# Addresses of the weights and of the linears' operands, modulo 512 bytes

## The chip, the core and the metric

The kernel runs on one core of one Trainium2 chip. The metric is the time of one execution on the device in microseconds (us); the profile is of one such execution. A change of less than 0.2%, about 5 us, can't be told from none by such measurements.

## What is computed

Two transformer-like blocks in float32, one after the other, on 256 tokens of width 1024. The first has a feed-forward network, a mixer (attention with forget gates beside a gated delta rule), attention to 256 memory tokens, and a second feed-forward network. The second is run twice (two layers), each time with a feed-forward network, a mixer (a short convolution beside a state-space scan), another feed-forward network and a gated projection. Nearly all the work is in matrix products with weights that are each used once:

```python
def swiglu(x, w_gate, w_up, w_down):            # D_MODEL = 1024, D_FF = 2816; six of these
    return (jax.nn.silu(x @ w_gate) * (x @ w_up)) @ w_down

def second_block(x, p, ...):
    for i in range(DEPTH_2):                    # 2
        h = h + 0.5 * swiglu_2(rmsnorm(h, ffn1_norm[i]), ffn1_wg[i], ffn1_wu[i], ffn1_wd[i])
        h = h + hybrid_mixer_2(rmsnorm(h, mix_norm[i]), w_in[i], ...)
        h = h + 0.5 * swiglu_2(rmsnorm(h, ffn2_norm[i]), ffn2_wg[i], ffn2_wu[i], ffn2_wd[i])
        gate = jax.nn.sigmoid(rmsnorm(h, ple_norm[i]) @ ple_w_gate[i])
        h = h + gate * (p[i] @ ple_w_proj[i])
    return rmsnorm(h, final_norm)
```

## The kernel before

The program is written out by hand for each engine; the method `order` lays down one plan of steps, and each engine's program walks through that plan. Semaphore counts order the engines against each other.

A linear is computed with its weights as the stationary operand and the activations, features on the partitions and 256 tokens along the free dimension, as the moving one. Weights come in chunks of 128 x 1024 float32 (512 KB): SyncE loads a chunk into one of four `w_raw` buffers, ScalarE rounds it to `w_hi` (line 2139), VectorE subtracts to get `w_lo` (line 1432), each with four buffers. An activation operand is a `Split`: a `hi` and a `lo` tensor of [128, tiles, 256]. In `tile` each 128 x 128 block of weights then takes three matmuls of 256 columns: `w_hi` with `x.hi`, `w_hi` with `x.lo`, `w_lo` with `x.hi`, all added in one `acc` bank. Each of the three loads its own stationary block (a `LDWEIGHTS`, row PEld in the profile); so while one matmul streams its 256 columns, the next block of 128 columns is loaded. A chunk makes 24 matmuls of this kind. For three linears (`tokens_out`) the weights are the moving operand, with 512 columns.

The operands are: `xn`, the normed input of most linears; `f1_hidden`, `f2_hidden`, `g10_hidden`, `g20_hidden`, `g11_hidden`, `g21_hidden`, between gate/up and down in the six feed-forward networks (in the profile f_hidden and g_hidden, without their numbers); `memn`, `mixed` and `mem_o` in the first block; `m20_sc_in`, `m20_yn`, `m20_merged` and the same of `m21` in the mixers of the second; `ple0_xn`, `ple0_px` and those of `ple1` in the gated projections.

Tensors in SBUF stand one behind the other in the order in which they are allocated, each at a multiple of 32 bytes of its partition. All chunks, blocks and tiles begin at multiples of 512 bytes from the start of their tensor, so the address of an operand minus that of the weights, modulo 512, is the same for all matmuls of a linear. Below it is called the distance. Before, all weight buffers begin at 32 modulo 512.

Of the kernel before, what the change touches and what calls it, by code (L numbers as in the profile page):

```python
# [6 lines left out]
F32 = mybir.dt.float32  # L7
F32R = mybir.dt.float32r
# [5 lines left out]
P = 128  # L14
# [11 lines left out]
CE = 1024  # L26
# [2 lines left out]
NORM_PAUSE = 5  # L29
RMS_DELAY = 8  # L30
RAW, SPLIT = 4, 4


CONSTS = ["ident", "tri", "ones", "later", "tri64", "later64", "strict64",
# [41 lines left out]
class Done:  # L76
# [5 lines left out]
    def __init__(self, sem, unit=1):  # L82
        self.sem, self.unit, self.n, self.at = sem, unit, 0, {}
# [143 lines left out]
class Split:  # L227


    def __init__(self, k, name, tiles, stack=None, width=T):  # L230
        self.hi = k.sb(name + "_hi", [P, tiles, width], F32R, stack)
        self.lo = k.sb(name + "_lo", [P, tiles, width], F32R, stack)
        self.tag, self.ready = name, [None] * tiles
        self.rms_pending = False

# [13 lines left out]
class Kernel:  # L249


    def __init__(self, nc, ctx, ap):
        self.nc, self.ctx, self.ap = nc, ctx, ap
        self.pe = Done(self.sem("tensor_done"))
        self.dve = Done(self.sem("vector_done"))
        self.act = Done(self.sem("scalar_done"))
        acc = [ctx.enter_context(nc.psum_tensor(f"acc{i}", [P, 4 * T], F32)) for i in range(2)]
        small = [ctx.enter_context(nc.psum_tensor(f"small{i}", [P, 512], F32)) for i in range(4)]
        self.acc = Ring("acc", [b[:, :] for b in acc])
        self.small = Ring("small", [b[:, :] for b in small])  # L260
        self.h = self.sb("h", [P, KT, T])
        self.h_tok = [None] * KT
        self.consts = self.sb("consts_sb", [P, len(CONSTS), P])
        self.params = self.sb("params_sb", [P, N_PARAMS])
        self.sq = self.sb("squares", [P, 4, T])
        self.rms_rows = Ring("rms_rows", [self.sb(f"rms_rows{i}", [P, T])[:, :] for i in range(4)])
        self.rms_cols = Ring("rms_cols", [self.sb(f"rms_cols{i}", [P, 2])[:, :] for i in range(4)])
        self.tmp = Ring("tmp", [self.sb(f"tmp{i}", [P, 4 * T])[:, :] for i in range(2)])
        self.xn = Split(self, "xn", KT)
        self.eps, self.one = self.sb("eps", [P, 1]), self.sb("one", [P, 1])  # L270
        self.raw = [self.sb(f"w_raw{i}", [P, CE]) for i in range(RAW)]
        self.w_hi = [self.sb(f"w_hi{i}", [P, CE], F32R) for i in range(SPLIT)]
        self.w_lo = [self.sb(f"w_lo{i}", [P, CE], F32R) for i in range(SPLIT)]
        self.landed = {}
        self.plan, self.deferred, self.counts = [], [], {}
        self.at = 0

    def sb(self, name, shape, dtype=F32, stack=None):
        return (stack or self.ctx).enter_context(self.nc.sbuf_tensor(name, shape, dtype))

    def sem(self, name):
        return self.ctx.enter_context(self.nc.semaphore(name))
# [203 lines left out]
    def hybrid_mixer(self, mem):  # L486
        with ExitStack() as scope:
            sb = lambda n, s, st=scope: self.sb("m1_" + n, s, F32, st)
            mem.x = Split(self, "memn", KT, scope)
            m = self.m1 = Scope()  # L490
            m.mem = mem
            m.q, m.k = sb("fq", [P, 4, T]), sb("fk", [P, 4, T])
            m.v = sb("fv", [P, 2, 512])
            m.ls, m.ls_tmp = sb("ls", [P, 2, 8]), sb("ls_tmp", [P, 2, 8])
            m.F, m.neg_ls = sb("fox_F", [P, 2, FOX_H]), sb("fox_neg_ls", [P, 4, P])
            m.stat = sb("fox_stat", [P, FOX_H, 6])
# [2095 lines left out]
```

## Time and profile before

| what | value |
|---|---|
| median of 3 runs | 2438.5 us (2434.12 to 2438.85) |
| the profiled execution | 2437.99 us, span 2435.6 us |
| mean granted TensorE clock | 0.969 |
| TensorE busy: matmuls, weight loads | 2278.2 us, 2223.5 us |
| VectorE, ScalarE busy | 1600.2 us, 1195.6 us |
| DMA queue of the weights | 48.4% of 16 engines, 373.69 MB |

The span goes from the first to the last instruction. Busy time counts an engine as busy while any of its instructions runs; matmuls overlap, so the time that one adds is the distance between two starts, not the length of its record. PE are the matmuls, PEld the loads of the stationary operand, DVE is VectorE, ACT is ScalarE.

### The profile page before, as it was taken

How to read it: one execution, taken by the hardware profiler on the slowest of the kernel's cores; microseconds unless marked ns; L12 is line 12 of the kernel's file. 1: busy time of each engine (PE TensorE's matmuls, PEld its weight loads, DVE VectorE, ACT ScalarE, POOL GpSimd, SP SyncE). 2: the span in 40 equal slices, each digit the busy share in tenths (PEclk: the TensorE clock that was granted, in tenths of full speed). 3: DMA queues.
4: the chain of work that ended last, by engine and by line, in shares of the span. 5: the costliest groups of instructions: out<-in, count | busy, mean ns of one | idle time of the engine just before them, and what ended most of it. 6: DMA issues, size and time to landing. Idle time of an engine off the chain costs nothing.

```text
span 2435.6 us, 42627 instructions
## 1 busy us (share of the span) xinstructions
PE 2278.2 (94%) x18610; PEld 2223.5 (91%) x18610; DVE 1600.2 (66%) x2250; ACT 1195.6 (49%) x1521; POOL 6.1 (0%) x12
## 2 busy tenths in 40 slices
PE   7998889888998999998998999999999989999997
PEld 7998789687998999998998999999999889899996
DVE  6655775465664665577777666576557787766655
ACT  5444533354544444555556544455454455654443
POOL 0000000000000000000000000000000000000000
PEclk9998899898999999999999999999999999999998
DMA  7653422243565465454344555555645543455652
GB/s 215 200 187 117 120 88 70 69 139 104 182 199 165 148 199 186 146 171 147 113 142 153 186 185 187 173 163 185 198 148 166 155 129 120 150 182 173 194 183 87
DMA packets 261673, 379.21 MB, mean 156 GB/s; under 512 B 11536, under 2 KB 146704, under 8 KB 261360
## 3 DMA queue, kind: packets, MB, share of 16 engines
q1 hardware_dynamic: 260880, 373.69, 48.4%
q8 instruction: 145, 2.38, 0.4%
q0 software_dynamic: 608, 2.82, 0.3%
q14 instruction: 40, 0.33, 0.0%
HBM read 375.42 MB, written 1.05 MB: 155 GB/s over the span
## 4 chain that ended last, share of the span: by engine, by line
PE 69%; DVE 20%; ACT 8%; issue 2%; DMA 1%; ACTq 0%; SPq 0%; DVEq 0%
PE acc L1026 62%; DVE w_lo L1432 7%; PE small L1026 6%; ACT w_hi L2139 2%; ACT squares L2160 1%; DVE m_x L1524 1%; DVE squares L1452 1%; DVE m_decay L2028 1%; DVE m_bc L1524 1%; ACT xn_hi L2152 1%; DVE m_conv_out L1524 1%; DVE m_conv_in L1876 0%; DMA w_raw<-w_in_dram 0%; DVE h L1485 0%; ACT m_x L2197 0%
## 5 line engine op out<-in xcount | busy, mean ns | idle before, releaser
L1432 DVE TENSOR_TENSOR w_lo<-w_raw,w_hi 128x1024 fp32r<-128x1024 f32 x708 | 852.7, 1223 | 527.2 <-ACT w_hi L2139 526.4
L1026 PE MATMUL acc<-xn_hi,w_hi 128*128 128x256 f32 x3648 | 1049.0, 288 | 52.6 <-DVE w_lo L1432 43.4
L1026 PE MATMUL acc<-xn_lo,w_hi 128*128 128x256 f32 x3648 | 1028.9, 282 | 0.0
L1026 PE MATMUL acc<-xn_hi,w_lo 128*128 128x256 f32 x3648 | 1027.8, 282 | 0.0
L2139 ACT CAST w_hi<-w_raw 128x1024 fp32r<-128x1024 f32 x708 | 724.1, 1046 | 469.0 <-PE acc L1026 451.2
L1026 PEld LDWEIGHTS acc<-xn_hi,w_hi 128*128 128x128 f32 x3648 | 703.0, 193 | 63.1 <-DVE w_lo L1432 47.7
L1026 PEld LDWEIGHTS acc<-xn_lo,w_hi 128*128 128x128 f32 x3648 | 705.4, 193 | 3.4 <-issue 2.7
L1026 PEld LDWEIGHTS acc<-xn_hi,w_lo 128*128 128x128 f32 x3648 | 701.8, 192 | 0.0
L1026 PE MATMUL acc<-g_hidden_hi,w_lo 128*128 128x256 f32 x704 | 199.3, 283 | 0.0
L1026 PE MATMUL acc<-g_hidden_hi,w_hi 128*128 128x256 f32 x704 | 199.3, 283 | 0.0
L1026 PE MATMUL acc<-g_hidden_lo,w_hi 128*128 128x256 f32 x704 | 199.3, 283 | 0.0
L1026 PEld LDWEIGHTS acc<-g_hidden_lo,w_hi 128*128 128x128 f32 x704 | 134.0, 190 | 0.0
L1026 PEld LDWEIGHTS acc<-g_hidden_hi,w_lo 128*128 128x128 f32 x704 | 133.9, 190 | 0.0
L1026 PEld LDWEIGHTS acc<-g_hidden_hi,w_hi 128*128 128x128 f32 x704 | 133.9, 190 | 0.0
L2188 ACT ACTIVATE tmp<-tmp 128x512 f32<-128x512 f32 x66 | 41.7, 632 | 145.9 <-DVE tmp L1503 145.9
L1026 PE MATMUL acc<-f_hidden_hi,w_hi 128*128 128x256 f32 x352 | 99.6, 283 | 0.0
L1026 PE MATMUL acc<-f_hidden_hi,w_lo 128*128 128x256 f32 x352 | 99.6, 283 | 0.0
L1026 PE MATMUL acc<-f_hidden_lo,w_hi 128*128 128x256 f32 x352 | 99.6, 283 | 0.0
L1026 PE MATMUL acc<-m_yn_hi,w_hi 128*128 128x256 f32 x256 | 73.0, 285 | 6.5 <-DVE w_lo L1432 6.5
L1026 PE MATMUL acc<-m_yn_hi,w_lo 128*128 128x256 f32 x256 | 71.7, 280 | 0.0
L1026 PE MATMUL acc<-m_yn_lo,w_hi 128*128 128x256 f32 x256 | 71.5, 279 | 0.0
L1026 PEld LDWEIGHTS acc<-f_hidden_hi,w_lo 128*128 128x128 f32 x352 | 67.6, 192 | 0.0
(368 smaller groups left out, 3037.2 us busy)
## 6 DMA issues: line engine op xcount, KB each, us to landing
w_raw<-w_in_dram SPq DMA_DIRECT2D x188, 512.0 KB, 3.8
w_raw<-ffn_wg_dram SPq DMA_DIRECT2D x88, 512.0 KB, 4.7
w_raw<-ffn_wu_dram SPq DMA_DIRECT2D x88, 512.0 KB, 4.0
w_raw<-ffn_wd_dram SPq DMA_DIRECT2D x88, 512.0 KB, 3.9
w_raw<-ffn_w_gate_dram SPq DMA_DIRECT2D x44, 512.0 KB, 4.8
w_raw<-ffn_w_up_dram SPq DMA_DIRECT2D x44, 512.0 KB, 4.5
w_raw<-ffn_w_down_dram SPq DMA_DIRECT2D x44, 512.0 KB, 3.8
w_raw<-m_w_out_dram SPq DMA_DIRECT2D x32, 512.0 KB, 4.3
```

Source lines behind the costliest of these rows:

```text
L1026: return e.matmul(out, lhs, rhs, start=start, stop=True, skip_group_check=True)
L1432: e.tensor_tensor(lo, k.raw_view(i), hi.bitcast(F32), SUB).then_inc(dve.inc("w_lo", i), 1)
L1452: e.tensor_tensor(sq[:, 0:2, :], sq[:, 0:2, :], sq[:, 2:4, :], ADD).then_inc(dve.inc(), 1)
L1524: e.scalar_tensor_tensor(out=c.dst[:, i, :], in0=c.src[:, i, n:n + T], scalar=k.param(c.weight, c.n_tiles * n + c.tile0 + i), in1=c.dst[:, ...
L2028: e.tensor_scalar(blk(st.m.buf, n), blk(bank.buf, n), s.neg_cum[:, st.i, h:h + 1], 0.0, ADD, MIN).then_inc(dve.inc("ss_decay", s.L, st.n), 1)
L2139: e.copy(k.w_hi[i % SPLIT][:, 0:c.nk * c.nc], k.raw_view(i)).then_inc(act.inc("w_hi", i), 1)
L2152: e.activation(s.x.hi[:, i, :], s.src[:, i, :], ACT.Copy, scale=k.param(s.gain, i)).then_inc(act.inc("xn_hi", s.n, i), 1)
L2160: e.activation(k.sq[:, :, :], s.src, ACT.Square).then_inc(act.inc("squares", s.n), 1)
L2188: e.activation(g, g, ACT.Silu).then_inc(act.inc("hidden_silu", name, b), 1)
```

## The change

`sb` takes two more arguments and places a tensor at a chosen address modulo `line`, with a filler tensor ahead of it where needed. Weights are placed at multiples of 512 bytes; each named operand begins at its number in `OPERAND_AT` modulo 512, which is then its distance to the weights; tensors without a number begin at multiples of 64 bytes. No tensor changes its size, and no engine's instructions change in number or order.

```diff
+BANK = 512
+OPERAND_AT = {"xn": 32, "f1_hidden": 96, "f2_hidden": 160, "g10_hidden": 224, "g20_hidden": 288, "g11_hidden": 352,
+              "g21_hidden": 416, "ple0_xn": 192, "ple1_xn": 128, "m20_yn": 480, "m21_yn": 448, "m20_merged": 384,
+              "m21_merged": 320, "m20_sc_in": 192, "m21_sc_in": 416, "memn": 224, "mixed": 352, "mem_o": 160}
...
-        self.hi = k.sb(name + "_hi", [P, tiles, width], F32R, stack)
-        self.lo = k.sb(name + "_lo", [P, tiles, width], F32R, stack)
+        at = OPERAND_AT.get(name, 0)
+        self.hi = k.sb(name + "_hi", [P, tiles, width], F32R, stack, BANK, at)
+        self.lo = k.sb(name + "_lo", [P, tiles, width], F32R, stack, BANK, at)
...
-        self.w_hi = [self.sb(f"w_hi{i}", [P, CE], F32R) for i in range(SPLIT)]
-        self.w_lo = [self.sb(f"w_lo{i}", [P, CE], F32R) for i in range(SPLIT)]
+        self.w_hi = [self.sb(f"w_hi{i}", [P, CE], F32R, None, BANK) for i in range(SPLIT)]
+        self.w_lo = [self.sb(f"w_lo{i}", [P, CE], F32R, None, BANK) for i in range(SPLIT)]
...
-    def sb(self, name, shape, dtype=F32, stack=None):
-        return (stack or self.ctx).enter_context(self.nc.sbuf_tensor(name, shape, dtype))
+    def sb(self, name, shape, dtype=F32, stack=None, line=64, at=0):
+
+        stack = stack or self.ctx
+        begin = -(-self.nc.sbuf_base // 32) * 32
+        if (at - begin) % line:
+            stack.enter_context(self.nc.sbuf_tensor(name + "_gap", [P, (at - begin) % line // 4], F32))
+        return stack.enter_context(self.nc.sbuf_tensor(name, shape, dtype))
```

The distances that follow from the order of allocation, in bytes:

| operand | before | after |
|---|---|---|
| `xn` | 448 | 32 |
| `f1_hidden`, `f2_hidden` | 0, 0 | 96, 160 |
| `g10_hidden`, `g20_hidden`, `g11_hidden`, `g21_hidden` | 0 each | 224, 288, 352, 416 |
| `memn`, `mixed`, `mem_o` | 0, 192, 0 | 224, 352, 160 |
| `m20_sc_in`, `m21_sc_in` | 384, 384 | 192, 416 |
| `m20_yn`, `m21_yn` | 64, 64 | 480, 448 |
| `m20_merged`, `m21_merged` | 64, 64 | 384, 320 |
| `ple0_xn`, `ple1_xn` | 0, 0 | 192, 128 |
| `ple0_px`, `ple1_px` | 0, 0 | 0, 0 |

Before, the weights and all these operands begin 32 bytes past a multiple of 64. After, the weights begin at a multiple of 64, and so do the operands whose distance is one.

## Rows read from the trace of the kernel before

**Rows 1.** Page, parts 1 and 4: busy time; chain by engine, by line.

```profile
PE 2278.2 (94%) x18610; PEld 2223.5 (91%) x18610; DVE 1600.2 (66%) x2250; ACT 1195.6 (49%) x1521; POOL 6.1 (0%) x12
...
PE 69%; DVE 20%; ACT 8%; issue 2%; DMA 1%; ACTq 0%; SPq 0%; DVEq 0%
PE acc L1026 62%; DVE w_lo L1432 7%; PE small L1026 6%; ACT w_hi L2139 2%; ACT squares L2160 1%; DVE m_x L1524 1%; DVE squares L1452 1%; DVE m_decay L2028 1%; DVE m_bc L1524 1%; ACT xn_hi L2152 1%; DVE m_conv_out L1524 1%; DVE m_conv_in L1876 0%; DMA w_raw<-w_in_dram 0%; DVE h L1485 0%; ACT m_x L2197 0%
```

**Rows 2.** Page, part 5, linears: count behind x, then busy us, mean ns.

```profile
L1026 PE MATMUL acc<-xn_hi,w_hi 128*128 128x256 f32 x3648 | 1049.0, 288 | 52.6 <-DVE w_lo L1432 43.4
...
L1026 PE MATMUL acc<-g_hidden_hi,w_hi 128*128 128x256 f32 x704 | 199.3, 283 | 0.0
...
L1026 PE MATMUL acc<-f_hidden_hi,w_hi 128*128 128x256 f32 x352 | 99.6, 283 | 0.0
```

**Rows 3.** Stretches: width; busy us (count): PE, PEld, DVE, ACT, POOL; clock, DMA.

```profile
640.00:710.00 70.00, 70.00 (x620) 70.00 (x620) 47.68 (x53) 33.24 (x38) 0.00 (x0) 1.00 0.63 199
1400.00:1500.00 100.00, 100.00 (x851) 100.00 (x850) 66.49 (x72) 46.72 (x55) 0.00 (x0) 1.00 0.59 185
730.00:780.00 50.00, 50.00 (x419) 50.00 (x419) 22.09 (x20) 20.31 (x23) 0.00 (x0) 1.00 0.59 184
1330.00:1356.00 26.00, 26.00 (x232) 26.00 (x231) 16.76 (x15) 12.33 (x13) 0.00 (x0) 1.00 0.57 194
2140.00:2168.00 28.00, 28.00 (x240) 28.00 (x239) 17.09 (x17) 12.81 (x13) 0.00 (x0) 1.00 0.56 189
484.00:497.00 13.00, 13.00 (x113) 13.00 (x112) 5.70 (x6) 7.50 (x10) 0.00 (x0) 1.00 0.52 163
570.00:580.00 10.00, 10.00 (x86) 10.00 (x85) 4.27 (x6) 6.17 (x9) 0.00 (x0) 1.00 0.52 157
2408.00:2416.00 8.00, 8.00 (x69) 8.00 (x69) 6.22 (x9) 3.63 (x5) 0.00 (x0) 1.00 0.00 0
998.50:1003.00 4.50, 4.50 (x43) 4.50 (x42) 0.76 (x1) 0.80 (x1) 0.00 (x0) 1.00 0.89 306
```

**Rows 4.** TensorE's timeline in a stretch with `sc_in`: start us, length us.

```profile
1241.77 0.28 PE L1026 MATMUL acc<-m_sc_in_hi,w_hi 128*128 128x256 f32 x1
...
1243.08 0.29 PE L1026 MATMUL acc<-m_sc_in_hi,w_lo 128*128 128x256 f32 x1
```

**Rows 5.** Chain, longest pieces in order of time: start, length us, count.

```profile
27.37 176.25 PE acc L1026 x1524
...
806.53 177.34 PE acc L1026 x1524
...
1325.76 48.98 PE acc L1026 x432
1389.93 180.68 PE acc L1026 x1524
...
2203.55 182.83 PE acc L1026 x1524
```

**Rows 6.** Shares of the chain by line in 205:335, 985:1220, 1255:1306, 1795:2031, 2066:2121.

```profile
by line: PE acc L1026 25.8%; PE small L1026 18.7%; DVE m_conv_out L1524 9.8%; DVE w_lo L1432 7.4%; issue 4.6%; ACT w_hi L2139 3.7%; ACT m_conv_out L2197 3.0%; DVE m_conv_in L1546 2.8%; DVE h L1485 1.9%; PE small L1163 1.5%; ACT squares L216
...
by line: PE acc L1026 22.1%; DVE w_lo L1432 20.1%; ACT w_hi L2139 8.1%; issue 7.5%; DVE m_decay L2028 4.1%; DVE m_bc L1524 4.1%; DVE m_x L1524 4.1%; PE small L1026 3.7%; DVE m_conv_in L1876 2.5%; DVE m_decay L2036 2.0%; ACT m_x L2197 1.9%; 
...
by line: PE acc L1026 37.4%; DVE w_lo L1432 13.7%; DVE tmp L1970 6.3%; ACT w_hi L2139 6.2%; DVE m_x L1963 4.8%; DVE tmp L1959 4.5%; ACT squares L2160 4.2%; ACT tmp L2389 4.2%; issue 3.0%; DVE squares L1452 2.8%; DVE m_yn_lo L1975 2.7%; ACT 
...
by line: DVE w_lo L1432 23.0%; ACT w_hi L2139 9.0%; issue 8.5%; DVE m_x L1524 8.1%; PE acc L1026 7.2%; DMA w_raw<-w_in_dram 4.9%; DVE m_decay L2028 4.1%; DVE m_bc L1524 4.0%; PE small L1026 4.0%; DVE m_conv_in L1876 2.5%; ACT m_x L2197 2.4%
...
by line: PE acc L1026 34.7%; DVE w_lo L1432 16.8%; DVE tmp L1959 6.2%; DVE tmp L1970 5.8%; ACT w_hi L2139 5.7%; DVE m_x L1963 4.5%; ACT squares L2160 3.9%; ACT tmp L2389 3.9%; issue 2.8%; DVE rms_rows L1467 2.6%; DVE squares L1452 2.6%; DVE
```

**Rows 7.** VectorE groups, shapes kept apart: count, busy us, mean ns.

```profile
L1432 DVE TENSOR_TENSOR w_lo<-w_raw,w_hi 128x1024 fp32r<-128x1024 f32 x708 | 852.7, 1223 | 527.2 <-ACT w_hi L2139 526.4
L1508 DVE TENSOR_TENSOR tmp<-tmp 128x512 f32<-128x512 f32 x66 | 45.7, 693 | 6.9
...
L1511 DVE TENSOR_TENSOR g_hidden_lo<-tmp,g_hidden_hi 128x512 fp32r<-128x512 f32 x44 | 30.5, 693 | 30.2 <-ACT g_hidden_hi L2190 30.2
```

## Prediction

> **What bounds the kernel now.** I read the page first. TensorE is busy for 94% of the span and the chain that ended last lies on it for 69%, 62% in the matmuls of line 1026 that write `acc`, the linears [rows 1]. So what counts is how many of these there are and how far one starts behind the other. The busy groups give the count: 3 x 3648 with `xn`, 3 x (704 + 352) with the hidden operands of the six feed-forward networks; every other operand has 256 or fewer of each kind [rows 2]. Their "mean ns" (282 to 288) is no price: it is the length of one record, and the records overlap.
>
> The price is the distance between starts, the pitch. A window in which TensorE is busy throughout gives it: width over the number of matmuls, after taking off the 2.4 or so that were still in flight at its left edge (0.28 us each, at about 0.117). At a granted clock of 1.00, its 2.4 GHz level, in every row, the pitches are [rows 3]:
> - `xn`, 448 bytes from the weights modulo 512: 70.00/(620 - 2.4) = 113.3 ns in one stretch, 100.00/(851 - 2.4) = 117.8 in another. Same instructions, same addresses: two levels, each held for a whole stage.
> - hidden operands, distance 0: 50.00/(419 - 2.4) = 120.0; `mem_o` and `ple_xn`, also at 0, 119.6 and 120.1.
> - `yn`, distance 64: 113.2 in layer 0, 117.8 in layer 1. `mixed`, distance 192: 117.5.
> - `sc_in`, distance 384: eleven pitches from 1241.77 to 1243.08, 119.1 [rows 4].
>
> `mem_o` is used in the halved blocks of `w_o`'s kind, the hidden operands in column blocks as `yn` is, and `ple_xn` is made by the same pre-norm as `xn`; so neither the loops nor the producer explains the 120, and distance does, as far as five distances can tell. The feed-forward networks lie on the chain whole: their six chain pieces of 1524 matmuls are each 996 of gate/up and all 528 of down, 996 x 113.3 + 528 x 120 = 176.2 against 176.25 for the first network [rows 5].
>
> Outside the feed-forward networks the linears are mostly hidden. In the mixers' stretches the chain is on these matmuls for 25.8% of 130 us, 22.1% of 235, 37.4% of 51, 7.2% of 236 and 34.7% of 55 [rows 6]; the rest is the split of the weights on VectorE and ScalarE, the convolutions and the waits for them. That is 33.5 + 51.9 + 19.1 + 17.0 + 19.1 = 141 us, with some 18 more I put for the memory attention, 159 us: about 1370 matmuls with `xn` at 115.6, against 6 x 996 = 5976 in gate/up.
>
> **The change part by part.** No instruction is added, removed or moved on any engine, no wait and no DMA changes. Only addresses do: the weights go from 32 to 0 past a multiple of 512, and each operand gets a distance of its own.
>
> VectorE and ScalarE first, since their operands move too (the split's input from 0 to 192 bytes of its first output). The subtraction that makes `w_lo` takes 1223 ns, with its inputs 0 apart; 512 elements take 693 ns with both inputs in `tmp`, 0 apart, and the same 693 with `tmp` and a hidden operand, 64 apart [rows 7]. I price this at nothing: the bound on both sides is the last digit, 1 ns of 708 splits, 0.7 us.
>
> TensorE is the whole sum. For the pitch at each of the new distances no row of before exists: `xn` goes to 32, the feed-forward operands to 96, 160, 224, 288, 352 and 416, none of which occurs. The nearest rows bound it: 113.3 below, 120.0 above. The narrow matmuls with `xn` as the stationary operand, 43 - 2.4 in 4.50 us, run at about 111 with 32 columns to stream instead of 256 [rows 3], so a load of 128 columns alone keeps TensorE that long and `xn` has no more than 2 ns left to gain below 113.3. It has 6.7 ns to lose up to the 120.0 of distance 0. That the weights now begin at a multiple of 64 instead of 32 past one has no row either; I leave it inside these bounds. For the hidden operands it is the other way about: nothing to lose within these bounds, 6.7 ns to gain.
>
> I take 117.8 for all the new distances. It is the upper of the two levels at 64 and at 448, the only one seen at 192, and for `xn` at 32, which lies between 0 (120.0) and 64 (113.2 and 117.8, mean 115.5), it is the middle. The sum then is:
> - `xn` in gate/up, four networks now at 113.3 (chain pieces of 176.25 to 177.34): 4 x 996 x 4.45 ns = +17.7 us. The two that run at 117.8 (180.68 and 182.83): 0.
> - `xn` in the mixers, from 115.6: 1370 x 2.2 = +3.0.
> - hidden operands, 6 x 528 x -2.2 = -7.0.
> - `yn` and `merged` of layer 0, 432 matmuls in one chain piece of 48.98 us [rows 5], 113.4 to 117.8: +1.9; layer 1, already there, 0.
> - `mem_o`, `ple_xn`, `sc_in`, some 400 on the path from 120: -0.9.
>
> Together +14.7 us. The profiled execution took 2438.0 us (span 2435.6 and 2.4 around it), half a microsecond under the median of 2438.5; that makes 2452.7, and about 2453.
>
> The Trainium skill speaks against any effect. By its page "SBUF — State Buffer", section "Who interferes with whom", TensorE has two read ports of its own, one for the streamed operand and one for the loads of the stationary one, and it never waits on anyone; "TensorE: Matmul & The Clock Gate", Part 2, adds that loading the next weights takes no read bandwidth from the running matmul. By that the addresses are indifferent and the sum is 0, 2438. The trace disagrees: 113.3 against 120.0 at one clock, with the same instruction.
>
> **The rivals.**
> 1. `xn` at 32 is as bad as 0, or worse. For: 32 is, with 480, the nearest of the new distances to 0, and 384, also one of the farther ones, shows 119.1 without being 0. Against: 64 on one side shows 113. Price: 4 x 996 x 6.67 + 2 x 996 x 2.2 + 1370 x 4.4 = 26.6 + 4.4 + 6.0 = 37 us, less 7 to 8 from the hidden operands and with `yn` +1.9: +31, 2469. Beyond 120 no row goes; each further ns on `xn` is 7.3 us.
> 2. All the new distances are good (the other side). The mechanism would be that the load of the next weights and the streamed operand read one memory at once and meet most at equal addresses, and that a step of 32 takes them apart. For: every operand that shows 120.0 is at 0, and two of the four others reach 113.3. Against: 192 and 384 don't. Price at 113.3: hidden 3168 x -6.67 = -21.1, the two networks of `xn` at 117.8 2 x 996 x -4.45 = -8.9, the mixers 1370 x -2.2 = -3.0, `yn` and `merged` of layer 1 420 x -4.45 = -1.9, `mem_o`, `ple_xn` and `sc_in` 400 x -6.67 = -2.7: -37.6, 2400. If only `xn` gets there and the others stop at 117.8: -8.9 - 3.0 - 7.0 - 0.9 = -20, 2418. It decides at one point: the other terms of my sum make -3.0 us, which 5976 matmuls use up with 0.5 ns; so the time falls if the mean pitch of `xn` in gate/up, now (4 x 113.3 + 2 x 117.8)/6 = 114.8, stays below 115.3.
> 3. `xn` keeps its two levels and its mean, and only the hidden operands gain, to 117.8: -7.0 - 0.9 + 1, about -7, 2431. Two levels at one address show that the level isn't set by the distance alone, which speaks for it.
> 4. Distance is not what tells the operands apart, or the terms cancel: 2438. For it: the two levels at one address. Against: every operand at distance 0 that a row shows is at 119.6 to 120.1, and none at another distance is. The rule of "SBUF — State Buffer" in the Trainium skill, above, would give this case.
>
> **How the numbers follow.** My forecast, 117.8 nearly everywhere, gets 0.28; rival 1 0.22; rival 2 0.30 (0.15 for each of its two sizes); rival 3 0.10; rival 4 0.10. So the decision is close to even, and the predicted time is that of the likeliest single case, 2453. Were it right, its own range would be 2444 to 2461 (the pitch of `xn` one ns either way). The whole range must take in both signs: from 2400, where all is at 113.3, to 2474, where `xn` is at 120 and a little above; beyond these I leave 0.2. Measurement tells 0.2%, 5 us, from no change. Slower by more than that: the forecast and rival 1, 0.50. Faster: rivals 2 and 3, 0.40. Within: 0.10.
>
> **What would show it.** The pitch of `xn` in the six gate/up stages, from windows with TensorE busy throughout: 100 us should hold about 851 matmuls; 885 is rival 2, 836 rival 1. In the down stages 50 us should hold about 427 instead of 419, 444 by rival 2, 419 by rival 4. The chain pieces of 1524 matmuls should all be near 179.5 us. The split on VectorE should still take 1223 ns, and the counts on every engine the same. The prediction is wrong if `xn` at 32 stands below 115.3 or at 120; it is right for the wrong reason if the stretches in the mixers, and not gate/up, give the difference.

## The result, and the profile after

The changed kernel takes 2446.7 us, the median of 5 runs (2443.73 to 2449.92), against 2436.6 of the kernel before in the same comparison: a ratio of 1.0044, 95% interval 1.003 to 1.0058. It is slower by about 10 us. The forecast was 2453 with a range of 2400 to 2474, and slower at 0.50.

The page of the changed kernel, parts 1, 4 and 5 (busy time; chain by engine, by line; the split of the weights):

```profile
PE 2295.3 (94%) x18610; PEld 2239.7 (91%) x18610; DVE 1600.2 (65%) x2250; ACT 1194.6 (49%) x1521; POOL 6.0 (0%) x12
...
PE 69%; DVE 20%; ACT 8%; issue 2%; DMA 0%; SPq 0%; ACTq 0%; DVEq 0%
...
L1442 DVE TENSOR_TENSOR w_lo<-w_raw,w_hi 128x1024 fp32r<-128x1024 f32 x708 | 852.5, 1223 | 535.0 <-ACT w_hi L2149 534.3
```

Counts are those of [rows 1]; VectorE's busy time is too, to the tenth, and the split is at 1223 ns as in [rows 7]. TensorE alone is longer, 2295.3 us against 2278.2. The linears' line is now 1036.

The pitch tells why. Stretches of the changed kernel with TensorE busy throughout, gate/up of the six networks and then their down stages (order f1, f2, g10, g20, g11, g21; columns as in [rows 3]):

```profile
43.00:143.00 100.00, 100.00 (x852) 100.00 (x851) 66.07 (x72) 47.25 (x54) 0.00 (x0) 1.00 0.61 189
622.00:722.00 100.00, 100.00 (x859) 100.00 (x858) 66.61 (x72) 47.23 (x54) 0.00 (x0) 1.00 0.61 190
824.00:924.00 100.00, 100.00 (x860) 100.00 (x859) 66.58 (x73) 47.23 (x54) 0.00 (x0) 1.00 0.61 190
1414.00:1514.00 100.00, 100.00 (x860) 100.00 (x859) 66.58 (x73) 47.23 (x54) 0.00 (x0) 1.00 0.62 189
1642.00:1742.00 100.00, 100.00 (x852) 100.00 (x851) 66.06 (x71) 47.27 (x54) 0.00 (x0) 1.00 0.61 187
2233.00:2333.00 100.00, 100.00 (x860) 100.00 (x859) 66.62 (x72) 47.23 (x54) 0.00 (x0) 1.00 0.61 190
149.00:199.00 50.00, 50.00 (x419) 50.00 (x418) 23.41 (x21) 20.18 (x23) 0.00 (x0) 1.00 0.60 190
728.00:778.00 50.00, 50.00 (x424) 50.00 (x423) 23.66 (x21) 20.56 (x24) 0.00 (x0) 1.00 0.56 190
930.00:980.00 50.00, 50.00 (x425) 50.00 (x424) 26.14 (x26) 20.80 (x24) 0.00 (x0) 1.00 0.61 190
1520.00:1570.00 50.00, 50.00 (x431) 50.00 (x430) 26.35 (x27) 21.26 (x24) 0.00 (x0) 1.00 0.59 194
1748.00:1798.00 50.00, 50.00 (x419) 50.00 (x419) 26.36 (x26) 20.53 (x23) 0.00 (x0) 1.00 0.57 189
2339.00:2389.00 50.00, 50.00 (x424) 50.00 (x423) 26.38 (x26) 20.65 (x24) 0.00 (x0) 1.00 0.57 190
```

The gate/up stages of f1, g10, g11 and g21 in the kernel before; those of f2 and g20 are the first two of [rows 3]:

```profile
39.00:139.00 100.00, 100.00 (x885) 100.00 (x884) 69.39 (x75) 48.67 (x56) 0.00 (x0) 1.00 0.62 195
819.00:919.00 100.00, 100.00 (x885) 100.00 (x884) 68.52 (x74) 48.37 (x55) 0.00 (x0) 1.00 0.61 195
1629.00:1729.00 100.00, 100.00 (x885) 100.00 (x884) 68.89 (x74) 48.10 (x56) 0.00 (x0) 1.00 0.61 193
2221.00:2321.00 100.00, 100.00 (x852) 100.00 (x851) 66.17 (x71) 46.94 (x54) 0.00 (x0) 1.00 0.59 187
```

The PE count is the reading: 100/(852 - 2.4) is 117.7 ns, 860 gives 116.6; before it was 113.3 in four of these stages and 117.8 in two, those of g20 and g21. One matmul more or less in the count is 0.14 ns in 100 us and 0.3 ns in 50. Taken from one start to the next, the levels of these two profiles are 113.33, 116.67, 117.78, 118.34, 118.67 and 120.00 ns, each to 0.02 ns wherever it recurs, so 117.7 and 117.8 are one level, and 116.6 and 116.7 another. In the down stages 419 is still the old 120.0 (hidden operands at 96 and 352), 424 and 425 are 118.6 and 118.3 (160, 416 and 224), 431 is 116.7 (288).

The chain of the changed kernel, its six longest pieces (start, length us, count):

```profile
27.11 180.67 PE acc L1036 x1524
...
607.47 178.87 PE acc L1036 x1524
809.23 178.69 PE acc L1036 x1524
...
1397.04 179.97 PE acc L1036 x1524
...
1625.78 181.25 PE acc L1036 x1524
...
2216.37 180.95 PE acc L1036 x1524
```

They sum to 1080.4 us. Before, the four of 1524 matmuls in [rows 5] and the two others,

```profile
605.29 177.27 PE acc L1026 x1524
...
1618.01 176.26 PE acc L1026 x1524
```

gave 1070.6. So 9.8 of the 12.2 us by which the profiled span grew, from 2435.6 to 2447.8, are in the six networks; the other 2.4 are outside.

The pitches alone do not make up a piece. That of g20, 179.97 us, is 2.2 longer than 996 and 528 matmuls at 116.67 ns. Its first 10 us:

```profile
1397.04:1407.04 10.00, 10.00 (x69) 10.00 (x69) 4.34 (x5) 4.89 (x6) 0.00 (x0) 0.77 0.55 170
```

In the 10 us before, TensorE was busy for 7.67 us; then the granted clock was 0.50, its 1.2 GHz level, for the first 4 us of the stage, with 20 matmuls in them, and rose to 1.00 while TensorE stayed busy throughout. The first 10 us of g21 stand at 0.78, of g11 at 0.94, of the other three at 1.00; before, f2 stood at 0.90, g10 at 0.89 and g21 at 0.77. With the pitches from start to start this makes 4.9 us of the six pieces after the change and 4.3 before.

### The profile page after: what moved, and what is told of

It reads as the page before. It is cut to its first block, busy times and chain, and to the rows that moved or that the text cites. A ratio compares the mean times of both kernels' runs of the same rounds, so it can differ in the third digit from the quotient of the medians.

```text
span 2447.8 us, 42627 instructions
## 1 busy us (share of the span) xinstructions
PE 2295.3 (94%) x18610; PEld 2239.7 (91%) x18610; DVE 1600.2 (65%) x2250; ACT 1194.6 (49%) x1521; POOL 6.0 (0%) x12
## 4 chain that ended last, share of the span: by engine, by line
PE 69%; DVE 20%; ACT 8%; issue 2%; DMA 0%; SPq 0%; ACTq 0%; DVEq 0%
PE acc L1036 63%; DVE w_lo L1442 6%; PE small L1036 6%; ACT w_hi L2149 2%; DVE m_x L1534 1%; ACT squares L2170 1%; DVE m_decay L2038 1%; DVE squares L1462 1%; ACT xn_hi L2162 1%; DVE m_conv_out L1534 1%; DVE m_decay L2046 1%; DMA w_raw<-ffn_w_gate_dram 0%; ACT m_decay L2443 0%; DVE h L1495 0%; DVE h L1503 0%
## 5 line engine op out<-in xcount | busy, mean ns | idle before, releaser
L1442 DVE TENSOR_TENSOR w_lo<-w_raw,w_hi 128x1024 fp32r<-128x1024 f32 x708 | 852.5, 1223 | 535.0 <-ACT w_hi L2149 534.3
L1036 PEld LDWEIGHTS acc<-f_hidden_lo,w_hi 128*128 128x128 f32 x352 | 66.7, 189 | 0.0
```

The costliest lines, as they stand in the source:

```text
L1036: return e.matmul(out, lhs, rhs, start=start, stop=True, skip_group_check=True)
L1442: e.tensor_tensor(lo, k.raw_view(i), hi.bitcast(F32), SUB).then_inc(dve.inc("w_lo", i), 1)
```

## The experiments

Theory 1 is the forecast's: the distance between the streamed operand and the weights sets which pitches are possible. The rival (theory 2 in the first expectations) is that the distance is indifferent and the levels have another cause. Apart from the two repeats, every kernel differs from the changed one only in the table of distances and in the place of the weights; what differs between their times beyond the spread of executions comes from addresses. Where every operand is set, `ple0_px` and `ple1_px` are too, which the changed kernel leaves at 0. Pitches are worked out as above, width over count less 2.4.

**Every operand at one distance: 64, 0, 32, 96.** One edit of the table, with 64 here and 0, 32 and 96 in the others:

```diff
-OPERAND_AT = {"xn": 32, "f1_hidden": 96, "f2_hidden": 160, "g10_hidden": 224, "g20_hidden": 288, "g11_hidden": 352,
+OPERAND_AT = {"xn": 64, "f1_hidden": 64, "f2_hidden": 64, "g10_hidden": 64, "g20_hidden": 64, "g11_hidden": 64,
...
```

> Every operand of the linears at 64 bytes from the weights, the weights at multiples of 512. Theory 1, the distance sets which pitches are possible: every linear runs at 113.3 or 117.8 ns, none at 120; with all at 113.3 the time is about 2400 us, with all at 117.8 about 2447, and as in the kernel before, where two of three stages with xn stand at 113.3, about 2423. Theory 2, the pitch is drawn at the entry to a stage and the distance has no part in it: pitches from 113.3 to 120 in some mixture, 2430 to 2450, and the down stages no better than 118.

> Every operand at distance 0. Theory 1: 120.0 ns in every linear, gate/up too; against the kernel before 4 x 996 x 6.67 + 2 x 996 x 2.2 ns in gate/up, 1370 x 4.4 in the mixers and some 4 us for yn and merged, together +41 us, about 2478. Theory 2: as the changed kernel, 2440 to 2450, with gate/up stages at several pitches.

> Every operand at distance 32. Theory 1: the gate/up stages at 116.7 or 117.8 as in the changed kernel, and the down stages at the same two pitches, since they now have the distance of xn; the down stages of the first and the fifth network, 120.0 in the changed kernel, gain 528 x 2.2 to 3.3 ns each; in all 2437 to 2446. Theory 2: down stages anywhere between 113.3 and 120.

> Every operand at 96. After the change the hidden stages at 96, 352 and 224 (all 96 modulo 128) read 118.3 to 120.0 ns. Theory 1c (modulo 128, 96 a class of its own between 32 and 0): 118.3 to 120 in every stage, 2460 to 2478 us. Rival (96 is like 32, and the hidden stages differ for another reason): 116.7 in gate/up and down, about 2443 us.

Measured: 64 took 2449.3 us, 1.0056 (1.0037 to 1.0075); 0 took 2478.2 us, 1.0181 (1.0153 to 1.0209); 32 took 2443.7 us, 1.0034 (1.0017 to 1.0052); 96 took 2479.5 us, 1.0188 (1.0164 to 1.0213). In each of the four profiles all six gate/up stages have one pitch to 0.2 ns, and so have all six down stages; the first of each kind, every operand at 0:

```profile
45.00:145.00 100.00, 100.00 (x836) 100.00 (x835) 64.63 (x69) 46.27 (x53) 0.00 (x0) 1.00 0.60 185
...
151.00:201.00 50.00, 50.00 (x419) 50.00 (x419) 23.74 (x21) 20.78 (x23) 0.00 (x0) 1.00 0.58 186
```

Every operand at 96:

```profile
45.00:145.00 100.00, 100.00 (x836) 100.00 (x835) 64.55 (x69) 46.41 (x53) 0.00 (x0) 1.00 0.58 182
...
151.00:201.00 50.00, 50.00 (x419) 50.00 (x419) 23.30 (x21) 20.07 (x22) 0.00 (x0) 1.00 0.58 190
```

Every operand at 32:

```profile
42.00:142.00 100.00, 100.00 (x860) 100.00 (x859) 66.92 (x72) 46.94 (x54) 0.00 (x0) 1.00 0.63 193
...
148.00:198.00 50.00, 50.00 (x431) 50.00 (x430) 23.95 (x21) 21.52 (x24) 0.00 (x0) 1.00 0.62 190
```

Every operand at 64:

```profile
43.00:143.00 100.00, 100.00 (x851) 100.00 (x851) 66.14 (x71) 46.99 (x54) 0.00 (x0) 1.00 0.62 189
...
149.00:199.00 50.00, 50.00 (x427) 50.00 (x427) 23.96 (x21) 21.00 (x24) 0.00 (x0) 1.00 0.62 190
```

At 0 and at 96 the pitch is 120.0 with either operand, at 32 it is 116.6, at 64 117.8. The rival is out: the same instructions take 2478 or 2444 us by the table alone. `xn` at 0, which the kernel before did not have, costs what the hidden operands at 0 did. For 0 and 32 the expected pitch and time came; 96 came out 1.5 us above its range of 2460 to 2478, as slow as 0. For 64 three times were left open, and the highest came: where `yn` had read 113.2, all twelve stages stood at the upper level.

The other engines are out as a cause too. In the first gate/up stage at 0 (45 to 145 us) all 832 differences between starts are 120 ns, also the 60 in which neither VectorE nor ScalarE ran anything; in that of the kernel before (39 to 139 us) they are 113 or 114 ns throughout, also in 45 such gaps. And `ple_xn` before, at distance 0, ran at 120.1 in a stretch without any DMA (2408.00:2416.00 in [rows 3]).

**The changed kernel with `xn` alone back at 448.**

```diff
-OPERAND_AT = {"xn": 32, "f1_hidden": 96, ...
+OPERAND_AT = {"xn": 448, "f1_hidden": 96, ...
```

> The changed kernel with xn alone put back to 448, its distance before. If xn is what made the change slower: gate/up back at 113.3 or 117.8, four of six at 113.3, so 13 us off the changed kernel, and the hidden operands' gain of 4 us is left: about 2433, under the kernel before. If the loss lies elsewhere (the hidden operands, the tensors moved to multiples of 64): about 2446.

It took 2432.7 us, 0.9997 (0.998 to 1.0014): the loss is gone. Gate/up of f2 and g10 and the down stages of f1 and g20 in this kernel:

```profile
623.00:723.00 100.00, 100.00 (x852) 100.00 (x851) 66.10 (x71) 47.21 (x54) 0.00 (x0) 1.00 0.61 187
822.00:922.00 100.00, 100.00 (x884) 100.00 (x884) 68.85 (x74) 48.07 (x56) 0.00 (x0) 1.00 0.64 194
...
148.00:198.00 50.00, 50.00 (x419) 50.00 (x418) 23.76 (x21) 20.77 (x23) 0.00 (x0) 1.00 0.63 187
...
1512.00:1562.00 50.00, 50.00 (x431) 50.00 (x430) 26.58 (x26) 21.55 (x24) 0.00 (x0) 1.00 0.59 191
```

`xn` is back at its two levels, 117.7 in f1 and f2 and 113.3 or 113.4 in the other four: not the two stages that had the upper level before. The down stages keep the pitches of the changed kernel (that of g21 alone goes from 118.6 to 117.5), so theirs doesn't come from where `xn` lies. So the move of `xn` from 448 to 32 is the loss, to within the 4 us of this interval. What the hidden operands gain by the pitches, 4 to 5 us, this comparison of times does not resolve.

**Every operand at 448, at 192, and the weights moved instead.** The first two are table edits. The third has every operand at 0 and the weights 64 bytes behind a multiple of 512, which is 448 from the weights again:

```diff
-        self.w_hi = [self.sb(f"w_hi{i}", [P, CE], F32R, None, BANK) for i in range(SPLIT)]
-        self.w_lo = [self.sb(f"w_lo{i}", [P, CE], F32R, None, BANK) for i in range(SPLIT)]
+        self.w_hi = [self.sb(f"w_hi{i}", [P, CE], F32R, None, BANK, 64) for i in range(SPLIT)]
+        self.w_lo = [self.sb(f"w_lo{i}", [P, CE], F32R, None, BANK, 64) for i in range(SPLIT)]
```

> Every operand at 448. Theory 1 (the distance of moving operand to weights decides which pitches are possible, and xn at 448 showed 113.3 and 117.8 ns, nothing else): gate/up and down at one of these two in every stage. All at 113.3: against the kernel before two gate/up networks gain 996 x 4.4 ns each and six hidden stages 528 x 6.7 ns each, 8.8 + 21.1 us, about 2407 us. Four stages in six at the lower level, as xn had them: about 2422 us. All at 117.8, as every operand at 64 had them: about 2448 us. Rival (only xn's own place counts, the hidden operands read at 120 wherever they are): about 2433 us, with down stages at 120.

> Every operand at a multiple of 512 and the weights 64 bytes behind one, so that the operands lie at 448 from the weights. Theory 1a (only the difference of the two addresses counts): 113.3 or 117.8 ns in every stage, 2407 to 2448 us, as the kernel with every operand at 448. Theory 1b (the operand's own address counts): 120.0 ns in every stage and about 2478 us, as with every operand and the weights at multiples of 512.

> Every operand at 192. Theory 1c (the distance counts modulo 128, so that 192 is 64): 113.3 or 117.8 ns in every stage, 2407 to 2449 us. Rival (it counts modulo 512, and 192 is a class of its own; the mixed stage of the kernel before, at 192, read 117.8, sc_in at 192 after the change 115.1): any other pitch in gate/up, 116.7 or over 118, 2440 to 2478 us.

The three are alike, and all faster than both kernels: 448 took 2418.8 us, 0.9946 (0.9927 to 0.9964); the moved weights 2420.3 us, 0.9934 (0.9897 to 0.997, which leaves out the slowest of its six runs); 192 took 2419.3 us, 0.9951 (0.9926 to 0.9975). Single runs of the moved weights spread from 2401.4 to 2437.9 us. Every operand at 448, gate/up of the six networks and the down stages of the first two:

```profile
43.00:143.00 100.00, 100.00 (x851) 100.00 (x850) 66.13 (x71) 46.84 (x54) 0.00 (x0) 1.00 0.60 189
622.00:722.00 100.00, 100.00 (x885) 100.00 (x884) 68.89 (x74) 48.05 (x56) 0.00 (x0) 1.00 0.61 193
823.00:923.00 100.00, 100.00 (x852) 100.00 (x851) 66.07 (x72) 47.23 (x54) 0.00 (x0) 1.00 0.60 188
1408.00:1508.00 100.00, 100.00 (x885) 100.00 (x884) 68.75 (x74) 48.11 (x55) 0.00 (x0) 1.00 0.61 194
1630.00:1730.00 100.00, 100.00 (x885) 100.00 (x884) 68.67 (x74) 48.19 (x55) 0.00 (x0) 1.00 0.61 194
2212.00:2312.00 100.00, 100.00 (x851) 100.00 (x850) 66.06 (x72) 47.23 (x54) 0.00 (x0) 1.00 0.59 188
149.00:199.00 50.00, 50.00 (x427) 50.00 (x426) 24.03 (x21) 20.96 (x24) 0.00 (x0) 1.00 0.59 190
728.00:778.00 50.00, 50.00 (x444) 50.00 (x443) 25.12 (x22) 21.77 (x24) 0.00 (x0) 1.00 0.63 198
```

Three gate/up stages at 113.3 (885) and three at 117.8 (851, 852). The down stage behind each has the same level, 427 (117.8) after 851, 444 (113.2) after 885; so it was in all six networks here, and also with the operands at 192 and with the weights moved. The pitches give the right size: against the kernel before one more gate/up stage is at the upper level, 996 x 4.45 ns = +4.4 us, and the down stages gain 3 x 528 x 6.7 and 3 x 528 x 2.2 ns = -14.1 us; that is -9.7, and the profiled spans differ by 2426.0 - 2435.6 = -9.6 us. That these agree to 0.1 us is in part luck: the six chain pieces differ by 1058.7 - 1070.6 = -11.9 us, of which the clock at the stages' entries makes 2.3, and 2.3 us came back outside them.

An operand at 0 with weights at 64 behaves as one at 448 with weights at 0, and not as one at 0 with weights at 0. The kernel before, with weights at 32, fits too: 120.0 where both are at 32. So in these runs the difference of the two addresses counts, and not the operand's own place.

The expectation for 192 came true in time and levels, but its theory, that 192 is the same as 64, did not: 192 has both levels and 2419 us, 64 the upper one alone and 2449.

**The same kernels once more.** The kernel with the moved weights, unchanged:

> The kernel with the weights 64 bytes behind a multiple of 512 and every operand at one, unchanged, once more. Theory 2 (the distance leaves two levels, and an execution falls anew into one of them at each stage): some of the six gate/up stages stand at another level than in the first profile, where five read 113.4 and that of g11 117.7; the time lies anywhere from 2401 to 2438 us. Rival (the program fixes the level of each stage): the same six pitches again, to 0.2 ns, and about 2411 us.

Gate/up of g10 and g20, in the first profile of it:

```profile
814.00:914.00 100.00, 100.00 (x885) 100.00 (x884) 68.49 (x74) 48.32 (x55) 0.00 (x0) 1.00 0.62 195
1392.00:1492.00 100.00, 100.00 (x884) 100.00 (x884) 68.69 (x74) 48.15 (x55) 0.00 (x0) 1.00 0.61 194
```

The same two stages in the second profile:

```profile
813.00:913.00 100.00, 100.00 (x852) 100.00 (x851) 66.14 (x71) 47.10 (x54) 0.00 (x0) 1.00 0.60 187
1402.00:1502.00 100.00, 100.00 (x851) 100.00 (x851) 66.11 (x72) 47.22 (x54) 0.00 (x0) 1.00 0.60 186
```

Both went from the lower to the upper level with no change of the program; the other four stages kept theirs. This execution took 2423.2 us, the one of the first profile 2411.1. Two more networks at the upper level, gate/up and down, are 2 x (996 + 528) x 4.45 ns = 13.6 us, against 12.2 measured. The two profiles come from two chips, but the chip is not needed for it: the six runs that spread from 2401.4 to 2437.9 us were on one. The changed kernel once more:

> The changed kernel, unchanged, once more. Theory 2 (an execution falls anew into one of the levels that a distance leaves at each stage): with xn at 32 the gate/up stages of f1 and g11, which read 117.7 ns in the first profile where the other four read 116.7, can stand at the other level, and so can others; the hidden stages, from 116.7 to 120.0, move among themselves too. Rival (the program fixes each stage's level): the same twelve pitches again, to 0.2 ns. Either way the time lies within 2443 to 2450 us and the ratio to the kernel before within 1.003 to 1.006.

It took 2444.0 us, 1.0047 (1.0022 to 1.0072). Gate/up of g10 and g11 and the down stage of f2 in this second profile of the changed kernel:

```profile
826.00:926.00 100.00, 100.00 (x851) 100.00 (x851) 66.12 (x71) 46.96 (x54) 0.00 (x0) 1.00 0.61 188
...
1638.00:1738.00 100.00, 100.00 (x860) 100.00 (x859) 66.65 (x72) 47.19 (x54) 0.00 (x0) 1.00 0.62 190
...
728.00:778.00 50.00, 50.00 (x419) 50.00 (x418) 23.47 (x21) 20.23 (x23) 0.00 (x0) 1.00 0.61 189
```

g10 has gone from 116.6 up to 117.8, g11 from 117.7 down to 116.6, the hidden operand of f2 from 118.6 to 120.0. The six chain pieces of this profile sum to 1076.8 us and its span is 2440.0, so here the work outside them took 1.7 us less than before, where the first profile had 2.4 more. The level is thus a matter of the execution, the set of levels one of the distance. What draws the level was not found.

**Steps of 16 bytes.** Weights 16 bytes behind a multiple of 512, with every operand at 64 (a distance of 48) and at 96 (a distance of 80). For room the eight weight buffers are slices of one tensor here:

```diff
-        self.w_hi = [self.sb(f"w_hi{i}", [P, CE], F32R, None, BANK) for i in range(SPLIT)]
-        self.w_lo = [self.sb(f"w_lo{i}", [P, CE], F32R, None, BANK) for i in range(SPLIT)]
+        pair = self.sb("w_pair", [P, 2 * SPLIT * CE + 4], F32R, None, BANK)
+        self.w_hi = [pair[:, 4 + CE * i:4 + CE * (i + 1)] for i in range(SPLIT)]
+        self.w_lo = [pair[:, 4 + CE * i:4 + CE * (i + 1)] for i in range(SPLIT, 2 * SPLIT)]
```

> Every operand at 64 and the weights 16 bytes behind a multiple of 512, a distance of 48. Theory 3a (steps of 32 bytes count, and a distance has the pitches of the next lower one): as every operand at 32, 116.7 ns in gate/up and down, about 2443 us. Theory 3b (as the next higher one): 113.3 or 117.8, 2401 to 2449 us. Theory 3c (finer steps count): a pitch that no kernel has shown; a single level of 113.3 would be about 2400 us.

> Every operand at 96 and the weights 16 bytes behind a multiple of 512, a distance of 80. Theory 3a (the next lower step of 32 counts): 113.3 or 117.8 ns, 2401 to 2449 us. Theory 3b (the next higher): 120.0 in every stage, about 2479 us. Theory 3c (finer steps count): another pitch; a single level of 113.3 would be about 2400 us.

48 took 2438.0 us, 0.9995 (0.9978 to 1.0011); 80 took 2453.9 us, 1.005 (1.0026 to 1.0074). The first gate/up stage at 48:

```profile
42.00:142.00 100.00, 100.00 (x860) 100.00 (x859) 66.84 (x72) 47.06 (x54) 0.00 (x0) 1.00 0.62 193
```

And at 80:

```profile
44.00:144.00 100.00, 100.00 (x849) 100.00 (x849) 65.83 (x72) 47.25 (x54) 0.00 (x0) 1.00 0.62 188
```

48 reads 116.6, as 32 does, in all twelve stages; 80 reads 118.1 in all twelve (118.10 from start to start), as no other did. So neither simple rule of rounding (theories 3a and 3b) holds for both, and no distance tried gives 113.3 alone.

48 took less than 32 in ratio, with the same pitches. In the two profiles the spans are 2432.2 and 2440.9 us, and 6.4 us of the difference are in the six chain pieces, which sum to 1068.5 and 1074.9. They are the clock at the entry to the stages again. The first 10 us of g20, every operand at 32 and then at a distance of 48:

```profile
1394.91:1404.91 10.00, 10.00 (x70) 10.00 (x69) 4.35 (x5) 4.85 (x6) 0.00 (x0) 0.77 0.55 170
```

```profile
1392.96:1402.96 10.00, 10.00 (x86) 10.00 (x86) 5.52 (x7) 6.04 (x8) 0.00 (x0) 0.98 0.71 220
```

Three stages at 32 began at 0.77, two at 0.90 and 0.94; at 48 one began at 0.90 and the others at 0.98 or above. Whether this is so in the executions that were not profiled, and whether the addresses have a part in it, is not shown.

## Why the prediction came out as it did

**What bounds the kernel** held. 9.8 of 12.2 us of the span are in the six chain pieces, where the sum had +17.7 - 7.0 = +10.7. The work outside gave 2.4 where the sum had 3.0 + 1.9 - 0.9 = +4.0; in the second profile of the changed kernel it gave -1.7, so that term lies within the spread of executions.

**VectorE and ScalarE at nothing** held: 852.5 us for the 708 splits, against 852.7, and 1194.6 us for ScalarE, against 1195.6.

**`xn` in gate/up, +17.7**, was too large. The 117.8 for a distance of 32, a middle between 0 and 64, had no row behind it; the profile has 117.7 twice and 116.6 or 116.7 four times. By stage the difference is 4.4, 3.4, 3.3, -1.2, 4.4 and -1.1 ns, in sum 13.2, times 996 is +13.1 us. The two networks put at 0 gained 1.2 and 1.1 us, since 116.6 is below their 117.8.

**Hidden operands, -7.0**, was too large as well. Taken at 117.8, they read 120.0, 118.6, 118.3, 116.7, 120.0 and 118.6, so 0 + 1.4 + 1.7 + 3.4 + 0 + 1.4 = 7.9 ns times 528, -4.2 us. A distance of 96 or 352 is no better than 0. So 117.8 was right for none of the six; at 192, where it was "the only one seen", the kernel with every operand there showed 113.3 as well.

**Luck in the total.** One term was 4.6 us too high and the other 2.8 too low, and that the errors partly cancel is luck: the total came out nearer than its terms. The pitches make 13.1 - 4.2 = +8.9 us (+9.3 from start to start), and about half a microsecond of the 9.8 is the clock at the stages' entries, for which the sum had no term. The range, 2400 to 2474, takes in the time of every kernel here but those with every operand at 0 or 96, and slower had a chance of 0.50; that the time lies in it shows little. What the runs bear out is that the pitch of `xn` in gate/up decides, and that it lies above 115.3 and below 120.

**The rivals.** Rival 1, 32 as bad as 0, is out at 116.6 against 120.0. Rival 2, all new distances good, is out for this table; its mechanism, that the load of the next weights and the streamed operand read one memory and meet, has for it that the difference of their addresses counts and the other engines do not, and against "most at equal addresses" that 96 is as slow as 0; which reads meet, if any, was not shown. The mean pitch of `xn` in gate/up is now 117.0, above the 115.3 at which the time would have stayed. With that rival 3 is out too, which had the mean unchanged at 114.8, though its reason held: `xn` has two levels at 32 as well. Rival 4, distance indifferent, is out by 2478 against 2419 us with the same instructions. The Trainium skill's "SBUF — State Buffer", section "Who interferes with whom", has TensorE's two read ports independent and TensorE never waiting on anyone. By that the addresses would be indifferent; this matmul's pitch, 113.3 to 120.0 by their distance, disagrees, and the measurement decides.

**A step that held only for its execution** was to take four stages at 113.3 and two at 117.8 as a property of the kernel before. With `xn` at 448 other stages stand high in other profiles, and an execution differs from the next by 4.4 us for each gate/up stage that changes its level, and by up to 2.2 us for each entry at the lower clock. A sum against one profile has that uncertainty in it.

## What to carry to other kernels

Where the linears are back to back on the path, read the pitch by stage and set it against the distance of the streamed operand to the weights: here a table of distances was worth 2.4% between every operand at 448 and every operand at 96 (1.0188/0.9946), with no instruction changed. A table of distances spread evenly made this kernel slower, through that of `xn`; every operand at one that was measured to be good, here 192 or 448, made it faster. The bad ones here were equal addresses (0) and 96. Another shape or type of matmul was not tried. Before a level is put down to the program, look at a second execution of the same one.

## What the runs showed of the hardware beyond that

- The pitch of the 128 x 128 by 256 fp32r matmul at a granted clock of 1.00 showed a set of levels for each distance: only 120.0 at 0 and at 96; 118.1 at 80; 116.6 at 48; 116.6 or 117.7 at 32; 113.3 or 117.8 at 192 and 448; 117.8 at 64 (and, by `yn` before, 113.2). Of most distances one or two profiles were taken, so a level may have been missed. At the clock's 2.4 GHz level 113.33, 116.67 and 120.00 ns are 272, 280 and 288 cycles, steps of 8; 117.78 and 118.10 lie between.
- A distance does not count modulo 128: as hidden operands 160 and 416 gave 117.5 to 120.0 where 32 and 288 gave 116.7, and 224 gave 118.3 where 96 and 352 gave 120.0. Modulo 256 is contradicted by none of these rows, 192 and 448 among them.
- With one distance for all operands a level drawn in gate/up was carried through the down stage behind it, in all six networks of each profile.
